# VectorE's first attention step ahead of the recurrence's last norm, and a new order of the first gate branches

### What does this kernel compute?

```python
def mixer_block(u, ...):
    hq, hf, hi, hg, aq, ak, av, gates = jnp.split(u @ w_in, SPLIT_POINTS, axis=-1)
    ...
    o = rms_norm(hgrn2_scan(q, kk, hi, log_g), hg_norm_w) * jax.nn.silu(hg)   # y_a, per head
    ya = chunk_band_attention(aq, ak, av, rel_bias)                            # y_b
    # inside: s = q @ k * Dh**-0.5 + bias; p = softmax(masked s); p @ v
    gate_a, gate_b = jnp.split(jax.nn.sigmoid(gates), 2, axis=-1)
    merged = gate_a * (y_a @ w_branch_a) + gate_b * (y_b @ w_branch_b)
    return merged @ w_out

h = x + mixer_block(rms_norm(x, norm_mix_w), ...)
h = h + jnp.square(jax.nn.relu(rms_norm(h, norm_mlp_w) @ w_up)) @ w_down
return rms_norm(h, norm_final_w)
```

### Which lines change?

VectorE prepares the bias of the first pair of heads and takes the first block's scores ahead of the norm of the recurrence's last unit; before, both stood behind it, at the head of attention. At the gates the branches that were left over run in the order (0,2), (0,3), (2,2), (1,3), (2,3) (unit, part) instead of (0,2), (0,3), (1,3), (2,2), (2,3). The counts that other engines wait for follow.

```diff
-        return {(1, 2): 7, (0, 2): 8, (0, 3): 9, (1, 3): 10, (2, 2): 11, (2, 3): 12}[i, part]
+        return {(1, 2): 7, (0, 2): 8, (0, 3): 9, (2, 2): 10, (1, 3): 11, (2, 3): 12}[i, part]
...
-                e.wait_ge(g_p, 8 * (u - U_GT + 1) if u > U_GT else 10)
+                e.wait_ge(g_p, 8 * (u - U_GT + 1) if u > U_GT else 11)
...
         def pe_gates(e):
-            for i in range(32):
-                for part in range(3 if i == 1 else 2 if i < 3 else 0, 4):
-                    if i < 2 and part == 3:
-
-                        for k in range(4):
-                            e.wait_ge(y_t[k], 112 if i == 0 and k > 1 else 128)
-                    pe_gate(e, i, part)
+            for i, part in [(0, 2), (0, 3), (2, 2), (1, 3), (2, 3)] + [(i, part) for i in range(3, 32) for part in range(4)]:
+                if i < 2 and part == 3:
+
+                    for k in range(4):
+                        e.wait_ge(y_t[k], 112 if i == 0 and k > 1 else 128)
+                pe_gate(e, i, part)
...
             dve_at_drain(e, 3)
             dve_at_drain(e, 5)
+
+            dve_bias(e, 0)
+            e.wait_ge(td_b, 2)
+            dve_scores(e, 0)
             dve_om(e, 15)
...
         def dve_attn(e):
-            dve_bias(e, 0)
             for P in range(64):
                 j, qt = P // 8, P % 8
-                if qt == 0:
-                    e.wait_ge(td_b, 2 * (j + 1))
-                dve_scores(e, P)
+                if P:
+                    if qt == 0:
+                        e.wait_ge(td_b, 2 * (j + 1))
+                    dve_scores(e, P)
                 if P:
                     dve_weighted(e, P - 1)
```

### What does the profiler show before the change?

How to read it: one execution, slowest core, us unless ns; L and a number is a source line. 1 busy time by engine, 2 the same in 40 slices (tenths; PEclk the granted TensorE clock), 3 DMA queues, 4 the chain that set the end, 5 groups by cost and what they waited for, 6 DMA issues and landing times.

```text
span 2028.5 us, 30002 instructions; the slowest of 8 cores (2021.5 to 2028.5 us)
## 1 busy us (share of the span) xinstructions
PE 1994.4 (98%) x11728; PEld 1019.3 (50%) x11728; DVE 825.3 (41%) x1019; ACT 488.2 (24%) x760; POOL 120.2 (6%) x228
## 2 busy tenths in 40 slices
PE   6999999999999999999999999999999999999997
PEld 4885455466566444444444444444444444444443
DVE  4526555644343322221124444444444444444427
ACT  4512567634444411111101300000000000000013
POOL 2000133310000000000000000000000000000000
PEclk9999999999999999999999999999999999999999
DMA  8854333422421383434464814444444433334424
GB/s 231 225 100 89 71 63 63 84 61 59 95 61 34 67 205 71 86 62 94 83 145 84 154 38 78 83 84 83 83 84 83 68 67 69 68 67 78 84 42 166
DMA packets 43563, 183.36 MB, mean 90 GB/s; under 512 B 28321, under 2 KB 28321, under 8 KB 29857
## 3 DMA queue, kind: packets, MB, share of 16 engines
q0 software_dynamic: 11664, 144.71, 38.3%
q1 hardware_dynamic: 31762, 36.73, 6.0%
HBM read 303.06 MB, written 8.39 MB: 154 GB/s over the span
## 4 chain that ended last, share of the span: by engine, by line
PE 97%; DMA 1%; DVE 1%; ACT 1%; issue 0%; POOL 0%; ACTq 0%; DVEq 0%; POOLq 0%; SPq 0%
PE ps L342 53%; PE ps L955 19%; PE ps L633 8%; PE ps L568 5%; PE ps L787 4%; PE ps L979 2%; PE ps L830 1%; PE ps L808 1%; DMA xt_c<-xw 1%; PE ps L985 0%; PE ps L689 0%; PE ps L553 0%; DVE xn_a L1270 0%; ACT junk L1001 0%; DMA ybT<-ybt_d 0%
## 5 line engine op out<-in xcount | busy, mean ns | idle before, releaser
L1461 DVE TENSOR_TENSOR hres<-hres,ps 128x2048 f32<-128x2048 f32 x119 | 272.2, 2287 | 243.8 <-PE ps L955 225.4
L342 PE MATMUL ps<-uT_own,wslot_a 128*128 128x512 bf16 x1536 | 347.8, 381 | 1.4 <-DVE uT_own L1497 1.4
L342 PEld LDWEIGHTS ps<-uT_own,wslot_a 128*128 128x128 bf16 x1536 | 150.0, 98 | 181.4 <-issue 5.1
L342 PE MATMUL ps<-uT_own,wslot_d 128*128 128x512 bf16 x1024 | 230.3, 379 | 0.0
L955 PE MATMUL ps<-wslot_c,hid_a 128*128 128x512 bf16 x896 | 202.5, 379 | 0.0
L955 PE MATMUL ps<-wslot_b,hid_b 128*128 128x512 bf16 x896 | 202.5, 379 | 0.0
L342 PEld LDWEIGHTS ps<-uT_own,wslot_d 128*128 128x128 bf16 x1024 | 100.2, 98 | 120.8
L955 PEld LDWEIGHTS ps<-wslot_b,hid_b 128*128 128x128 bf16 x896 | 87.6, 98 | 105.8
L955 PEld LDWEIGHTS ps<-wslot_c,hid_a 128*128 128x128 bf16 x896 | 87.6, 98 | 105.8
L1207 ACT ACTIVATE rr_a<-ps 128x512 f32<-128x512 f32 x64 | 38.2, 597 | 378.6 <-PE ps L342 378.6
L342 PE MATMUL ps<-uT_own,wslot_b 128*128 128x512 bf16 x576 | 128.7, 379 | 0.0
(11 more groups left out here) (329 smaller groups left out, 2274.9 us busy)
## 6 DMA issues: line engine op xcount, KB each, us to landing
wslot_a<-w_up POOLq DMA_DIRECT2D x8, 2048.0 KB, 23.8
wslot_c<-w_down POOLq DMA_DIRECT2D x8, 2048.0 KB, 16.5
wslot_d<-w_up POOLq DMA_DIRECT2D x8, 2048.0 KB, 23.7
wslot_b<-w_down POOLq DMA_DIRECT2D x8, 2048.0 KB, 16.8
wslot_a<-w_gate POOLq DMA_DIRECT2D x6, 1536.0 KB, 11.2
hres<-xw SPq DMA_DIRECT2D x8, 1024.0 KB, 22.6
wslot_b<-w_gate POOLq DMA_DIRECT2D x5, 1536.0 KB, 11.0
wslot_c<-w_gate POOLq DMA_DIRECT2D x5, 1536.0 KB, 10.8
```

Of the source, the lines that this page charges most:

```text
L342: ins = e.matmul(out, lhsT=lhs[i], rhs=rhs[i], start=i == 0, stop=i == len(lhs) - 1)
L1461: e.tensor_tensor(out=hres[:, t, :], in0=hres[:, t, :], in1=y, op=ALU.add).then_inc(y_d, 1)
```

### How fast was the old version?

| What | Value |
|---|---|
| median time of three runs | 2027.15 us |
| the profiled execution: its time, its span on the slowest core (core 4) | 2030.09 us, 2028.5 us |
| TensorE busy on core 4 | 1994.4 us, 98% |
| VectorE, ScalarE, GpSimd busy on core 4 | 41%, 24%, 6% |
| spans of cores 0 to 7 | 2024.0, 2022.7, 2024.2, 2025.3, 2028.5, 2022.7, 2023.9, 2021.5 us |
| granted clock from 429.8 to 433.8 us, cores 0 to 7 | 0.58, 1.00, 0.76, 0.88, 0.83, 0.57, 0.58, 1.00 |
| granted clock from 433.8 to 440.0 us, cores 0 to 7 | 1.00, 1.00, 0.88, 0.80, 0.56, 1.00, 0.99, 1.00 |
| TensorE's wait for the transposed attention tile, core 4 | 1.5 us (cores 0, 1, 5, 6: 0.3 to 0.4; cores 2 and 3: not listed) |

### Faster or slower?

Change in run time: -0.23%.

The changed kernel takes 2023.26 us where the kernel before takes 2028.04 us (medians of 15 executions each); the ratio is 0.9977, 95% interval 0.9969 to 0.9985. That is 0.23% or about 4.7 us. The forecast was 2022.0 us from 2027.15, a gain of 5.2 us. Its chances put 0.64 on a gain of over 0.2%; the interval, 0.15 to 0.31%, leaves open whether that came.

A forecast was written before the change was run, and what follows sets the result against it. TensorE, busy 98% of the span, was taken to bound the kernel. Core 4 would gain 2.3 + 3.4 + 1.5 = 7.2 us, a typical core 4.3; taking 5.2 gave 2022.0 us, between 2019.6 and 2025.2.

The forecast's parts named there:

- Its chances: For the whole kernel: 0.64 faster by over 0.2%, 0.31 within, 0.05 slower.
- of 2.9 us of waits at the start of attention about 2.3 go: Attention's start: second score block no longer waits 1.62 us; of the weighted sum's 1.30 us wait an estimated 0.6 stays.
- The wait left for GpSimd: Attention's start: the first weighted sum still waits for GpSimd's last product and two memsets, an estimated 0.6 us.
- the dip of the clock goes with the idle time: Projection behind attention's first waits: granted clock no longer falls to 1.2 GHz; 16 matmuls take 3.6 us instead of 6.30.
- the dip costs core 4 about 3.4 us: Two stretches at attention's start: lower clock loses about 3.4 us on core 4, near 1.7 on most others, none on two.
- a chain of the same length, put ahead, fills the wait for the transpose at the gates: Gates: a 1.89 us chain needing nothing late fills core 4's 1.51 us wait; other cores waited 0.4 us or less.
- core 4, the slowest, sets the time and would gain 7.2 us: Whole kernel: slowest core sets the time; core 4 gains 2.3 + 3.4 + 1.5 = 7.2 us.
- the two sums: Whole kernel: gains of 7.2 us for core 4 and 4.3 us for a typical core; 5.2 was taken.
- the typical core's sum: Whole kernel: a typical core gains 2.3 + 1.7 + 0.3 = 4.3 us.
- The slip of the norm behind late scores: Attention's start: late scores delay norm, product and memsets by up to 2.7 us, the clock still falls; 2029 us.

### Why was the prediction right, and where its sizes were off?

- **The main cause.** TensorE no longer stands idle at the start of attention while VectorE prepares the first scores. That took out 2.30 us of waiting, and with the idle time went a fall of TensorE's granted clock to its lower level, 1.2 GHz, worth 1.48 us on the median core. The attention half of the change alone brought 2023.84 against 2027.67 us, 3.8 us and a ratio of 0.9978, where the whole change brought 2022.75 against 2027.84 us, 5.1 us and a ratio of 0.9977.
- **That of 2.9 us of waits at the start of attention about 2.3 go: right.** From the first score block to the projection behind the first weighted sum 7.72 us became 5.42. The wait left for GpSimd was estimated at 0.6 us and measured 0.73.
- **That the dip of the clock goes with the idle time: right, and shown as cause and effect.** Six of eight cores had it in the profiled execution before, none after. With the waits kept and only filled with 23 matmuls that nothing uses, it went on all eight as well, and the kernel took 2025.50 against 2027.67 us, ratio 0.9988 (0.9979 to 0.9997). Where holding back GpSimd's last product cut the second block's wait from 1.62 to 0.59 us, it came on four cores. The Trainium skill, "TensorE: Matmul & The Clock Gate", section "HAM oscillation — how this bites in real kernels", describes kernels whose waits let the clock fall and which then start the next burst slow; the trace agrees, with 16 matmuls in 6.30 us after waits of 1.62 and 1.30 us, and 3.62 us without them.
- **That the dip costs core 4 about 3.4 us: too high.** The forecast came to this by multiplying the missing clock with the length of two stretches. In the first of them TensorE was busy for only 1.09 of 4.00 us, and time in which the engine waits anyway is not lost to the clock. The projection itself fell from 6.23 to 3.55 us, 2.7 us, and the weighted sum ahead of it from 0.71 to 0.46. Core 4 before, in that stretch:

```profile
429.80:433.80 4.00, 1.09 (x22) 0.87 (x22) 2.24 (x3) 2.45 (x5) 0.65 (x3) 0.83 0.00 0
```

- **That a chain of the same length, put ahead, fills the wait for the transpose at the gates: right.** From the first branch to unit 3 the gates took 8.81 to 10.30 us before and 8.41 to 8.64 after. On the median core that is 0.44 us. With the new order alone one core's transpose took 4.0 us to land, as long as on core 4 before, and TensorE did not wait for it. In the time the new order by itself could not be told from nothing: 2026.52 against 2027.67 us, ratio 0.9993 (0.9984 to 1.0003).
- **That core 4, the slowest, sets the time and would gain 7.2 us: this step failed, and taking 5.2, a value between the two sums, covered for it; that it came so close is in part luck.** Core 4 was the slowest of that one execution, with a long wait at the gates (1.51 us) and a long dip, but also because it came to attention 2.1 us later than the median core (425.89 against 423.76 us), which the change does not touch. In 25 executions of the kernel before, each of the eight cores was the slowest at least once, core 4 in three of them. In 13 executions of the changed kernel it was six different cores. The gain of the time, 4.7 us by the ratio and 5.1 by the medians, is nearer to the typical core's sum (4.3 forecast, 4.2 measured) than to 7.2.
- **The slip of the norm behind late scores, the feared way to a slower kernel, did not come.** With the scores ahead of it the norm started 0.27 us after VectorE came free and waited for ScalarE, so the scores were done early enough: they ended 1.5 us after TensorE's first score block started, where before they ended 5.4 us after it.
- **Part of the price was not what the rows seemed to say.** The bias of 1.77 us was not the cost of two instructions. Behind the norm it ran beside GpSimd's last product (1.27 us) and its second instruction took 1.444 us; moved ahead, or with the product held back, the pair takes 0.74. So about 1.0 of the 1.62 us of the scores' wait came from that overlap. Moving the bias alone already gave 2023.90 against 2027.67 us, ratio 0.9978 (0.9969 to 0.9987).
- **Left open.** The transpose that the gates wait for landed after 2.5 to 4.0 us on the eight cores of the profiled execution before, and after 2.3 to 2.4 us with the idle time filled; what makes it late was not tried.

### What carries over to other kernels?

Before moving work off a waiting engine's path, ask why the work is slow where it stands: the two instructions that made the scores late cost 1.77 us beside another engine's product and 0.74 us alone. On a kernel that keeps TensorE 98% busy, price a short idle stretch with what follows it too: 2.3 us of waits here cost another 1.5 us in matmuls at the lower clock. Count a clock's loss only over the time in which the engine works, and do not take the slowest core of one profiled execution for the core that always sets the time.

### What did the runs show that was not expected?

GpSimd's tensor_tensor held up VectorE's tensor_scalar, which has a single tensor, in SBUF: on all eight cores of the kernel before the bias pair took 1.77 us, its second instruction ending 0.2 us after the product did, and on all eight cores 0.74 us with the product elsewhere. The Trainium skill, "SBUF — State Buffer", section "Who interferes with whom", says that the two engines share one pair of ports which one instruction holds to its end, and that tensor_scalar can be of the kind that takes it; by that rule the second bias instruction waits for the product and runs after it. The trace agrees in the order, with 428.64 + 1.27 = 429.91 us for the product's end and 428.35 + 1.77 = 430.12 us for the bias's. That all of its work came after the product is not shown: the 0.21 us between the two ends are about half of the 0.40 to 0.48 us that the other instructions of this line take on core 4. VectorE's step on the scores, which reads one operand from PSUM, took 0.96 us beside the product (with the product held back) and 0.96 us without it.

Adding 23 matmuls whose results are thrown away made a kernel faster by 0.12% (interval 0.03 to 0.21%), with neither of the two waits at attention's start passed sooner.
